# Moving the head means one convolution block later, and the closing multiplications to ScalarE and VectorE, in a hybrid GLA and short-convolution block on eight cores

## The chip, the cores and the metric

One Trainium2 chip, eight cores, one launch. Each core computes 512 of the 4096 positions of the output, and nothing is exchanged between cores. A core has five engines with a queue each: TensorE (PE in the profile; PEld is its weight loads), VectorE (DVE), ScalarE (ACT), GpSimd (POOL) and SyncE (SP, which issues the DMAs). Each queue runs in order, and engines wait for each other by semaphores. The metric is device time in microseconds of the slowest core.

## The reference

One layer, in float32:

```python
n = rmsnorm(h, norm_w);  z = n @ w_in
q, k, v, g_gla, a_low, cb, cc, cu, g_conv = split(z)
log_a = log_sigmoid(a_low @ w_alpha_up + b_alpha) / 16
o_gla = gla_chunked(q / 8, k, v, log_a)          # 4 heads, chunks of 64
y_gla = rmsnorm(o_gla per head, gla_norm_w) * silu(g_gla)
y_conv = cb * conv3(cc * cu, conv_w, conv_b) * silu(g_conv)
h = h + concat(y_gla, y_conv) @ w_out
gate = sigmoid(h @ w_ple_gate + b_ple_gate)
h = h + gate * (p @ w_ple)
return rmsnorm(h, final_norm_w)
```

## The kernel before

Products keep float32 accuracy by splitting each factor into a high and a low part: ScalarE copies the high part (WH, YH, HH), VectorE or GpSimd subtracts it from the raw value for the rest (WL, YL, HL, HSQL), and TensorE adds three products per slice of 128 rows (`three`, L515 to L517). A product of one weight tile over 512 positions is 24 such matmuls into one of eight PSUM banks.

A core first runs through the 3584 positions ahead of its own in 14 steps to get its starting state (up to some 250 us), then turns to its own positions: q, keys, values, states, the gates g0 to g3, then four convolution blocks j = 0 to 3, then eight out tiles, eight ple tiles, and the gate tiles with the closing norm.

Order is written out by hand, one queue per engine. The bank of every product and the order in which a bank is reused stand in a table (`psum_uses`). `fill(name)` makes TensorE wait until the last content of that bank was read; `wait_filled` makes a reader wait for the product. The 40 weight tiles pass through a ring of five slots: SyncE loads tile n once the last product with tile n - 5 is filled, then ScalarE (`w_high`, L830) and GpSimd (`w_low`, L448) split it.

A convolution block j on TensorE is cc (two halves with a halo of two positions), cu (the same), gc, cb. ScalarE copies cc to ccs, VectorE multiplies it by cu, runs the three taps (cv), multiplies by Silu of gc (ScalarE, sgc) and by cb into y_raw. Into blocks 0 and 1 the attention heads are threaded, in pairs n = 0 to 3: `head_pair(n)` on TensorE reads the states (bank o n), ScalarE squares it (`head_square`, hsq), VectorE splits the square (`split_head_square`, HSQH and HSQL), `head_mean(n)` (L705, L706) averages it on TensorE into bank stat n, ScalarE takes Ln and Exp of that (`head_root`, rt, L986 and L989), and VectorE multiplies rt, the heads, the norm weight and the gate into y_raw (`gla_out`). Banks: o0 and o1 lie in 6 and 7, stat0, then o2 in 1, stat1, then o3 in 2, stat2 and stat3 in 6 and 7. The products of the blocks go round banks 3, 4, 5, 0; cc1's first half and gc1 both lie in 5. Ahead of a function whose table is not loaded stands a table load on ScalarE (ACT_TABLE_LOAD).

The closing part: gate tiles 0 to 4 run over all 512 positions, 5 to 7 first over one half of the positions, then over the other (gate5a, 6a, 7a, gate5b, 6b, 7b). For each: sigmoid on ScalarE (sig, L1116), two operations on VectorE (`mix`: times ple, plus res), square on ScalarE (out_sq, L1124). Tiles 0 to 5 get their norm weight from ScalarE (a copy with a scale, res, L830), and their squares are added on VectorE (acc); tiles 6 and 7 get the weight later on VectorE. After gate5b TensorE forms the mean of the first half (`out_mean`, L734 and L737), ScalarE takes its root (`out_root`, r_out, L1129 and L1131), and VectorE multiplies six tiles by it (L1156; tiles 6 and 7 with the weight, L1159), GpSimd the other two (L500); SyncE stores the half in three pieces (L431). At the end the same for the second half.

## Time and profile before

| what | before |
|---|---|
| median of 3 runs | 500.12 us (499.93 to 501.19) |
| the profiled execution | 499.06 us |
| its span, slowest core (core 0) | 497.3 us |
| spans of the eight cores | 497.3, 495.9, 496.5, 495.0, 494.4, 496.9, 494.9, 493.4 us |
| busy on core 0: PE, DVE, ACT, POOL | 468.5, 271.3, 263.5, 152.0 us |
| mean granted TensorE clock, cores | 0.973 to 0.987 |

The span runs from the first to the last instruction of a core; the execution has some time around it. Busy time says which engine has the most work; what ends late is read from waits and timelines of a stretch. In a timeline each row is one instruction, or several alike in a row: start, duration, engine, line, output and inputs, and in brackets how long the engine had idled in front of it and who released it. Matmul rows overlap, since matmuls are pipelined.

### The profile page before, as it was taken

To read this page: it belongs to the slowest core of one execution; us is meant where nothing else is said; L and a number is where in the kernel's file an instruction comes from. 1 tells how busy PE (TensorE), PEld (TensorE's weight loads), DVE (VectorE), ACT (ScalarE), POOL (GpSimd) and SP (SyncE) were. 2 spreads that over 40 slices of the span, in tenths; PEclk is the share of its full clock that TensorE was granted. 3 is DMA by queue.
4 is the path that set the end of the run, shared out by engine and by line. 5 is a ranking of instruction groups with operands and counts; after the bars stand their busy time and mean duration, and the time that the engine had idled before them with its cause. 6 is when DMAs were issued, how large, how long until landed. Compare 5 with 4: busy or idle time off the path is not lost. (4 is left out here: it accounts for less than half of the span.)

```text
span 497.3 us, 7089 instructions; the slowest of 8 cores (493.4 to 497.3 us)
## 1 busy us (share of the span) xinstructions
PE 468.5 (94%) x2766; PEld 413.1 (83%) x2766; DVE 271.3 (55%) x384; ACT 263.5 (53%) x458; POOL 152.0 (31%) x87
## 2 busy tenths in 40 slices
PE   5789899999999999999999999779999999999992
PEld 5778799999999998798988898769898888888981
DVE  4778888899999966824133131377413111006655
ACT  2576988777777765563013221768432222544463
POOL 2100000111111112955001331284675576724201
PEclk8779999999999999999999999999999999999997
DMA  7999778576653218110002248222233322242004
GB/s 188 324 292 285 229 220 262 184 210 209 206 169 123 86 45 257 43 42 2 1 0 86 86 116 262 50 80 87 84 86 90 123 84 86 84 128 84 2 0 169
DMA packets 15713, 64.22 MB, mean 129 GB/s; under 512 B 1632, under 2 KB 3904, under 8 KB 11712
## 3 DMA queue, kind: packets, MB, share of 16 engines
q1 hardware_dynamic: 15680, 63.77, 42.1%
q8 instruction: 22, 0.36, 0.3%
q14 instruction: 11, 0.09, 0.1%
HBM read 61.67 MB, written 2.10 MB: 128 GB/s over the span
## 5 line engine op out<-in xcount | busy, mean ns | idle before, releaser
L448 POOL TENSOR_TENSOR WL<-w_raw,WH 128x1024 fp32r<-128x1024 f32 x40 | 98.3, 2469 | 190.2 <-ACT WH L830 190.2
L515 PE MATMUL bank<-NH,WH 128*128 128x512 f32 (+2 forms) x240 | 80.9, 337 | 2.2 <-issue 2.2
L516 PE MATMUL bank<-NL,WH 128*128 128x512 f32 (+2 forms) x240 | 80.3, 335 | 0.0
L517 PE MATMUL bank<-NH,WL 128*128 128x512 f32 (+2 forms) x240 | 80.2, 334 | 0.0
L515 PE MATMUL bank<-KAH,XTH 128*128 128x272 f32 x224 | 67.4, 301 | 4.8 <-POOL XTL L448 4.2
L516 PE MATMUL bank<-KAL,XTH 128*128 128x272 f32 x224 | 67.3, 301 | 0.0
L517 PE MATMUL bank<-KAH,XTL 128*128 128x272 f32 x224 | 66.9, 299 | 0.0
L830 ACT ACTIVATE WH<-w_raw 128x1024 fp32r<-128x1024 f32 x40 | 41.5, 1056 | 37.1 <-DMA w_raw<-w_tiles_dram 37.1
L515 PEld LDWEIGHTS bank<-NH,WH 128*128 128x128 f32 x240 | 45.2, 188 | 7.6 <-issue 2.7
L515 PEld LDWEIGHTS bank<-KAH,XTH 128*128 128x128 f32 x224 | 44.8, 200 | 5.6 <-issue 5.2
L517 PEld LDWEIGHTS bank<-NH,WL 128*128 128x128 f32 x240 | 45.2, 188 | 4.9
L516 PEld LDWEIGHTS bank<-NL,WH 128*128 128x128 f32 x240 | 45.3, 189 | 4.7
L515 PE MATMUL bank<-XH,KDH 128*128 128x512 f32 x112 | 46.2, 413 | 0.3 <-DVE XL L1156 0.3
L516 PEld LDWEIGHTS bank<-KAL,XTH 128*128 128x128 f32 x224 | 44.7, 199 | 0.4
L517 PEld LDWEIGHTS bank<-KAH,XTL 128*128 128x128 f32 x224 | 44.6, 199 | 0.0
L516 PE MATMUL bank<-XL,KDH 128*128 128x512 f32 x112 | 44.1, 394 | 0.0
L517 PE MATMUL bank<-XH,KDL 128*128 128x512 f32 x112 | 44.1, 393 | 0.0
L1156 DVE TENSOR_TENSOR XL<-x_raw,XH 128x1024 fp32r<-128x1024 f32 x28 | 38.4, 1378 | 1.2 <-ACT XH L830 1.1
L448 POOL TENSOR_TENSOR NL<-xo,NH 128x514 fp32r<-128x514 f32 x8 | 11.7, 1465 | 86.7 <-ACT NH L830 86.7
L1156 DVE TENSOR_TENSOR XTL<-xt_raw,XTH 128x1024 fp32r<-128x1024 f32 (+1 forms) x28 | 32.9, 1174 | 0.2
L843 ACT ACTIVATE squares<-x_raw 128x1024 bf16<-128x1024 f32 x28 | 29.5, 1054 | 5.6 <-issue 3.1
L515 PE MATMUL bank<-HH,WH 128*128 128x256 f32 (+1 forms) x88 | 29.6, 336 | 0.0
(176 smaller groups left out, 980.4 us busy)
## 6 DMA issues: line engine op xcount, KB each, us to landing
w_raw<-w_tiles_dram SPq DMA_DIRECT2D x40, 512.0 KB, 3.8
x_raw<-x_pre_dram SPq DMA_DIRECT2D x13, 1024.0 KB, 6.6
xt_raw<-xt_pre_dram SPq DMA_DIRECT2D x12, 1024.0 KB, 6.7
xo<-x_own_dram SPq DMA_DIRECT2D x2, 1028.0 KB, 10.8
own_tok<-x_tok_dram SPq DMA_DIRECT2D x2, 1024.0 KB, 10.1
wv_raw<-w_v_dram SPq DMA_DIRECT2D x1, 2048.0 KB, 13.9
res<-x_own_dram SPq DMA_DIRECT2D x1, 2048.0 KB, 15.5
ka_raw<-w_ka_dram SPq DMA_DIRECT2D x4, 272.0 KB, 6.3
```

The lines of the kernel that those rows point to most:

```text
L448: pool.tensor_tensor(out_ap, raw_ap, hi_ap.bitcast(F32), ALU.subtract).then_inc(done, 1)
L515: nc.tensor.matmul(out_ap, hi, rhs_hi, start=start, stop=False)
L516: nc.tensor.matmul(out_ap, hi, rhs_lo, start=False, stop=False)
L517: return nc.tensor.matmul(out_ap, lo, rhs_hi, start=False, stop=stop)
L830: return nc.scalar.activation(out_ap, in_ap, ACT.Copy, **kw)
L843: nc.scalar.activation(squares[:], x_raw[p % 4][:, t], ACT.Square, accum_out=ssq[:, t:t + 1]).then_inc(x_sq, 1)
L1156: return nc.vector.tensor_tensor(out_ap, a, b, op)
```

## The change

Blocks. TensorE now runs head pairs 0 and 1 in block 0 as before, but means 0 and 1 between cc1 and cu1, head pairs 2 and 3 between gc1 and cb1, means 2 and 3 between cc2 and cu2. ScalarE runs Ln of both pairs, then Exp of both (`head_log` is split off `head_root`), in blocks 1 and 2 ahead of Silu. VectorE runs `gla_out` in blocks 1 and 2 ahead of the taps, and the split of squares 2 and 3 after conv(1). The y splits follow: the groups are (0), (1, 2, 3), (4, 5, 6), (7) instead of (0, 1, 2), (3, 4, 5), (6), (7).

Closing part. ScalarE scales all eight tiles by the norm weight. VectorE alone multiplies by r_out, in three operations for each half, over 4, 2 and 2 tiles; of the first half only the one over 4 tiles comes ahead of the last two mixes. GpSimd's part and the semaphore pool_out are gone; there are still six stores, each behind one of the operations.

```diff
-POOL_TILES = 2
+OUT_TILES = (slice(0, 4), slice(4, 6), slice(6, 8))
...
+        Y_GROUPS = ((0,), (1, 2, 3), (4, 5, 6), (7,))
...
-                for tiles, made, count in ((slice(POOL_TILES, middle), out_made, (KT - POOL_TILES) * half + middle - POOL_TILES),
-                                           (slice(0, POOL_TILES), pool_out, POOL_TILES * (half + 1)),
-                                           (slice(middle, KT), out_made, (KT - POOL_TILES) * (half + 1))):
-
-                    sp.wait_ge(made, count)
+                for i, tiles in enumerate(OUT_TILES):
+
+                    sp.wait_ge(out_made, len(OUT_TILES) * half + i + 1)
                     sp.dma_start(out[:, tiles, cols], res[:, tiles, cols]).then_inc(out_stored, 16)
...
-            for half, cols in enumerate(TAIL):
-                pool.wait_ge(out_rstd, 2 * half + 2)
-                for m in range(POOL_TILES):
-                    pool.wait_ge(h2_scaled, m + 1)
-                    pool.tensor_tensor(res[:, m, cols], res[:, m, cols], r_out[:, cols], ALU.mult).then_inc(pool_out, 1)
...
                 halo_tile(first + CC, f"cc{j}")
-                if j < 2:
-                    head_pair(2 * j)
+                if 0 < j < 3:
+                    head_mean(2 * j - 2)
+                    head_mean(2 * j - 1)
+                if j == 0:
+                    head_pair(0)
                 halo_tile(first + CU, f"cu{j}")
-                if j < 2:
-                    head_pair(2 * j + 1)
+                if j == 0:
+                    head_pair(1)
                 in_tile(first + GC, f"gc{j}")
-                if j < 2:
-                    head_mean(2 * j)
+                if j == 1:
+                    head_pair(2)
+                    head_pair(3)
                 in_tile(first + CB, f"cb{j}")
-                if j < 2:
-                    head_mean(2 * j + 1)
...
-                if j < 2:
-                    head_square(2 * j)
-                    head_square(2 * j + 1)
+                if 0 < j < 3:
+                    head_log(2 * j - 2)
+                    head_log(2 * j - 1)
+                    head_root(2 * j - 2)
+                    head_root(2 * j - 1)
+                if j == 0:
+                    head_square(0)
+                    head_square(1)
                 gc_silu(j)
+                if j == 1:
+                    head_square(2)
+                    head_square(3)
...
+            def final_scale(m, half, cols):
+
+                act.wait_ge(h2_sq, step_count(m, half))
+                copy(res[:, m, cols], res[:, m, cols], scale=vec[:, V_FIN + m:V_FIN + m + 1]).then_inc(h2_scaled, 1)
...
-                if m < KT - 2:
-
-                    act.wait_ge(h2_sq, step_count(m, half))
-                    copy(res[:, m, cols], res[:, m, cols], scale=vec[:, V_FIN + m:V_FIN + m + 1]).then_inc(h2_scaled, 1)
+                if (m, half) == (KT - 1, 1):
+                    final_scale(KT - 2, half, cols)
+                final_scale(m, half, cols)
...
-                if j < 2:
-                    split_head_square(2 * j)
-                    split_head_square(2 * j + 1)
+                if j == 0:
+                    split_head_square(0)
+                    split_head_square(1)
+                if 0 < j < 3:
+                    gla_out(2 * j - 2)
+                    gla_out(2 * j - 1)
...
-                if j < 2:
-                    gla_out(2 * j)
-                    gla_out(2 * j + 1)
+                if j == 1:
+                    split_head_square(2)
+                    split_head_square(3)
...
-            def scale_out(half):
-
-                cols = TAIL[half]
+            def scale_out(half, i):
+
+                cols, tiles = TAIL[half], OUT_TILES[i]
                 dve.wait_ge(out_rstd, 2 * half + 2)
...
+                dve.wait_ge(h2_scaled, step_count(tiles.stop - 1, half))
+                tt(res[:, tiles, cols], res[:, tiles, cols],
+                   r_out[:, cols].unsqueeze(1).broadcast_to([P, tiles.stop - tiles.start, OWN // 2]), ALU.mult).then_inc(out_made, 1)
...
                 if (m, half) == (WHOLE_GATES, 1):
-                    scale_out(0)
-            scale_out(1)
+                    scale_out(0, 0)
+            for half, i in ((0, 1), (0, 2), (1, 0), (1, 1), (1, 2)):
+                scale_out(half, i)
```

How the rows stand on the engines. On ScalarE, from the end of block 0 into block 1, before (rt0 and rt1 are the roots of pairs 0 and 1 out of banks 1 and 2, ccs the copies of cc1, WH4 and WH0 weight copies):

```order
L986 ACT_TABLE_LOAD
L986 ACTIVATE rt0_95<-bank1,eps 128x512 [waits bank_filled1]
L989 ACT_TABLE_LOAD
L989 ACTIVATE rt0_95<-rt0_95 128x512 [waits bank_read1]
L986 ACT_TABLE_LOAD
L986 ACTIVATE rt1_96<-bank2,eps 128x512 [waits bank_filled2]
L989 ACT_TABLE_LOAD
L989 ACTIVATE rt1_96<-rt1_96 128x512 [waits bank_read2]
L830 ACTIVATE YH_76<-y_raw_77 128x512 [waits bank_read4]
L830 ACTIVATE YH_76<-y_raw_77 128x512 [waits y_made] x2
L830 ACTIVATE ccs_87<-bank5 128x258 [waits bank_read0,bank_read5,bank_filled5]
```

and now:

```order
L825 ACTIVATE YH_76<-y_raw_77 128x512 [waits bank_read4]
L825 ACTIVATE ccs_87<-bank5 128x258 [waits bank_read0,bank_read5,bank_filled5]
L825 ACTIVATE ccs_87<-bank0 128x256 [waits bank_read0,bank_read5,bank_filled0]
L825 ACTIVATE WH4_120<-w_raw4_110 128x1024 [waits w_loaded4]
L825 ACTIVATE WH0_116<-w_raw0_106 128x1024 [waits w_loaded0]
L981 ACT_TABLE_LOAD
L981 ACTIVATE rt0_95<-bank1,eps 128x512 [waits bank_filled1]
L981 ACTIVATE rt1_96<-bank2,eps 128x512 [waits bank_filled2]
L986 ACT_TABLE_LOAD
L986 ACTIVATE rt0_95<-rt0_95 128x512 [waits bank_read1]
L986 ACTIVATE rt1_96<-rt1_96 128x512 [waits bank_read2]
L968 ACT_TABLE_LOAD [waits bank_read4]
```

The run of Ln and Exp has moved behind the copies of cc1 and two weight copies, with two loads instead of four, and ahead of Silu (sgc).

On VectorE in block 1, before (u is cc times cu, cv the taps, HSQH and HSQL the split of squares 2 and 3, y_raw from rt a head output):

```order
L1156 TENSOR_TENSOR u<-ccs,bank 128x258 [waits bank_filled3,bank_read0,bank_read5]
L1156 TENSOR_TENSOR u<-ccs,bank 128x256 [waits bank_filled4]
L1290 CAST HSQH_126<-hsq_91 128x512 [waits o_sq,bank_filled1,bank_read4,bank_read3]
L1156 TENSOR_TENSOR HSQL_93<-hsq_91,HSQH_126 128x512 [waits o_sq_hi]
L1290 CAST HSQH_127<-hsq_92 128x512 [waits bank_filled2,o_sq]
L1156 TENSOR_TENSOR HSQL_94<-hsq_92,HSQH_127 128x512 [waits o_sq_hi]
L1333 TENSOR_SCALAR cv<-u,vec 128x512
L1159 SCALAR_TENSOR_TENSOR cv<-u,vec,cv 128x512 [waits cv_step] x2
L1156 TENSOR_TENSOR cv<-cv,sgc 128x512 [waits cv_step,bank_read5]
L1156 TENSOR_TENSOR y_raw<-cv,bank 128x512 [waits bank_filled0,cv_step]
L1156 TENSOR_TENSOR y_raw<-rt_95,bank 128x256 [waits o_rstd]
```

and now, behind the same two u rows and most of the eight rows of head pairs 0 and 1:

```order
L1165 SCALAR_TENSOR_TENSOR y_raw<-y_raw,vec,sg 128x256 [waits bank_read4]
L1342 TENSOR_SCALAR cv<-u,vec 128x512
L1165 SCALAR_TENSOR_TENSOR cv<-u,vec,cv 128x512 [waits cv_step] x2
L1162 TENSOR_TENSOR cv<-cv,sgc 128x512 [waits cv_step,bank_read5]
L1162 TENSOR_TENSOR y_raw<-cv,bank 128x512 [waits bank_filled0,cv_step]
L1296 CAST HSQH_126<-hsq_91 128x512 [waits bank_filled1,o_sq]
L1162 TENSOR_TENSOR HSQL_93<-hsq_91,HSQH_126 128x512 [waits o_sq_hi]
L1296 CAST HSQH_127<-hsq_92 128x512 [waits bank_filled2,o_sq]
L1162 TENSOR_TENSOR HSQL_94<-hsq_92,HSQH_127 128x512 [waits o_sq_hi]
L1162 TENSOR_TENSOR u<-ccs,bank 128x258 [waits bank_filled5,bank_read4,bank_read3]
L1162 TENSOR_TENSOR u<-ccs,bank 128x256 [waits bank_filled0]
```

The splits have moved from in front of the taps to behind the last multiplication of the block, and the head outputs of pairs 0 and 1 now stand in front of the taps.

On VectorE at the end of the program, before (sig rows and the res rows after them are the last two mixes):

```order
L1156 TENSOR_TENSOR res<-res,r_out 128x256 [waits h2_scaled,out_rstd]
L1156 TENSOR_TENSOR res<-res,r_out 128x256 [waits h2_scaled] x3
L1159 SCALAR_TENSOR_TENSOR res<-res,vec,r_out 128x256 [waits h2_sq] x2
L1156 TENSOR_TENSOR sig_129<-sig_129,ple_sb 128x256 [waits bank_read5,bank_read2]
L1156 TENSOR_TENSOR res<-res,sig_129 128x256 [waits mixed]
L1156 TENSOR_TENSOR sig_130<-sig_130,ple_sb 128x256 [waits bank_read0,bank_read6]
L1156 TENSOR_TENSOR res<-res,sig_130 128x256 [waits mixed]
L1156 TENSOR_TENSOR res<-res,r_out 128x256 [waits h2_scaled,out_rstd]
L1156 TENSOR_TENSOR res<-res,r_out 128x256 [waits h2_scaled] x3
L1159 SCALAR_TENSOR_TENSOR res<-res,vec,r_out 128x256 [waits h2_sq] x2
```

and now:

```order
L1162 TENSOR_TENSOR res<-res,r_out 128x4x256 [waits h2_scaled,out_rstd]
L1162 TENSOR_TENSOR sig_129<-sig_129,ple_sb 128x256 [waits bank_read5,bank_read2]
L1162 TENSOR_TENSOR res<-res,sig_129 128x256 [waits mixed]
L1162 TENSOR_TENSOR sig_130<-sig_130,ple_sb 128x256 [waits bank_read0,bank_read6]
L1162 TENSOR_TENSOR res<-res,sig_130 128x256 [waits mixed]
L1162 TENSOR_TENSOR res<-res,r_out 128x2x256 [waits h2_scaled,out_rstd] x2
L1162 TENSOR_TENSOR res<-res,r_out 128x4x256 [waits h2_scaled,out_rstd]
L1162 TENSOR_TENSOR res<-res,r_out 128x2x256 [waits h2_scaled,out_rstd] x2
```

The last mixes have moved forward past the multiplications of four tiles of the first half, and each half is three operations.

## Rows read from the trace of the kernel before

**Rows 1.** Spans of all cores.

```profile
core 0: 497.3 us, clock 0.980
...
core 5: 496.9 us, clock 0.973
```

**Rows 2.** Waits of TensorE on core 0, 280 to 498: total us, times, longest.

```profile
PE bank L737 <- ACT out_sq L1124: 3.0, 2, 2.2
PE bank L515 <- issue: 2.2, 1, 2.2
PE bank L697 <- ACT rt L986: 2.0, 1, 2.0
PE bank L705 <- DVE HSQL L1156: 1.5, 1, 1.5
```

**Rows 3.** The same view of core 5.

```profile
PE bank L697 <- ACT rt L986: 1.2, 1, 1.2
```

**Rows 4.** Window of core 5: busy us (x) of PE, PEld, DVE, ACT, POOL; clock, DMA, GB/s.

```profile
323.00:328.00 5.00, 4.28 (x12) 3.45 (x13) 2.28 (x3) 4.98 (x8) 5.00 (x4) 0.66 0.08 34
```

**Rows 5.** Timeline of ScalarE, core 0, blocks 0 and 1.

```profile
311.35 1.06 ACT L830 ACTIVATE WH<-w_raw 128x1024 fp32r<-128x1024 f32 x1 [9.55 <-DMA w_raw<-w_tiles_dram]
312.43 1.28 ACT L986 ACT_TABLE_LOAD   x1
313.72 0.69 ACT L986 ACTIVATE rt<-bank,eps 128x512 f32<-128x512 f32 x1
...
323.94 0.64 ACT L830 ACTIVATE ccs<-bank 128x258 f32<-128x258 f32 x2
```

**Rows 6.** Timeline of TensorE, core 0, blocks 0 and 1.

```profile
300.52 0.40 PE L515 MATMUL bank<-NH,WH 128*128 128x512 f32 x1
...
306.56 0.28 PE L515 MATMUL bank<-NH,WH 128*128 128x258 f32 x1
...
314.46 1.16 PE L697 MATMUL bank<-q_diag,hist 128*128 128x128 f32 x8 [2.00 <-ACT rt L986]
```

**Rows 7.** Timeline of VectorE, core 0, blocks 0 and 1.

```profile
296.31 0.69 DVE L1156 TENSOR_TENSOR HSQL<-hsq,HSQH 128x512 fp32r<-128x512 f32 x1
...
321.12 1.73 DVE L1159 SCALAR_TENSOR_TENSOR y_raw<-y_raw,vec,sg 128x256 f32<-128x256 f32 x2
...
331.47 0.41 DVE L1290 CAST HSQH<-hsq 128x512 fp32r<-128x512 f32 x1
331.92 2.92 DVE L1156 TENSOR_TENSOR HSQL<-hsq,HSQH 128x512 fp32r<-128x512 f32 x1
```

**Rows 8.** Timeline of GpSimd, core 0, block 1.

```profile
320.90 1.27 POOL L448 TENSOR_TENSOR YL<-y_raw,YH 128x512 fp32r<-128x512 f32 x1 [6.07 <-ACT YH L830]
...
331.90 2.40 POOL L448 TENSOR_TENSOR WL<-w_raw,WH 128x1024 fp32r<-128x1024 f32 x1 [0.90 <-ACT WH L830]
```

**Rows 9.** Timeline of ScalarE, core 0, closing part.

```profile
480.79 0.51 ACT L830 ACTIVATE res<-res,vec 128x256 f32<-128x256 f32 x1
...
484.86 0.48 ACT L1116 ACTIVATE sig<-bank,vec 128x256 f32<-128x256 f32 x1
```

**Rows 10.** Timeline of VectorE, core 0, closing part.

```profile
486.80 0.41 DVE L1156 TENSOR_TENSOR sig<-sig,ple_sb 128x256 f32<-128x256 f32 x1
...
490.66 2.49 DVE L1156 TENSOR_TENSOR res<-res,r_out 128x256 f32<-128x256 f32 x4 [2.19 <-ACT r_out L1131]
493.07 0.87 DVE L1159 SCALAR_TENSOR_TENSOR res<-res,vec,r_out 128x256 f32<-128x256 f32 x2
```

**Rows 11.** DMA issues: count, KB each, median us to landing.

```profile
out_dram<-res SPq DMA_DIRECT2D x4, 256.0 KB, 2.5
out_dram<-res SPq DMA_DIRECT2D x2, 512.0 KB, 2.9
```

**Rows 12.** VectorE groups by shape, 0 to 280: count, busy us, mean ns, idle before.

```profile
L1156 DVE TENSOR_TENSOR XTL<-xt_raw,XTH 128x1024 fp32r<-128x1024 f32 x26 | 31.5, 1212 | 0.1
```

**Rows 13.** Weight tile loads (line 382), 280 to 340: landing.

```profile
DMA to landing us min/median/max: 3.7/4.2/11.1
```

More of the change, by code:

```diff
@@ L422, in _ @@
                     sp.dma_start(res[:], x_own[:, :, HALO:]).then_inc(res_loaded, 16)
[L424 removed]
             for half, cols in enumerate(TAIL):
[L426 to L430 removed]
+                for i, tiles in enumerate(OUT_TILES):
+                    sp.wait_ge(out_made, len(OUT_TILES) * half + i + 1)
                     sp.dma_start(out[:, tiles, cols], res[:, tiles, cols]).then_inc(out_stored, 16)
[L432 removed]
+            sp.wait_ge(out_stored, 16 * 2 * len(OUT_TILES))
         @block.gpsimd
@@ L485, in _ @@
                     w_low(n)
-                for n in ((0, 1, 2), (3, 4, 5), (6,), (7,))[j]:
+                for n in Y_GROUPS[j]:
                     y_low(n)
@@ L987, in head_root @@
                 last_read(mm, f"stat{n}")
+            def head_root(n):
                 wait_read(act, f"stat{n}")
@@ L1084, in _ @@
                 w_high(first + 1)
-                if j < 2:
-                    head_square(2 * j)
-                    head_square(2 * j + 1)
+                if 0 < j < 3:
[6 more added lines that the diff above has]
+                    head_square(1)
                 gc_silu(j)
+                if j == 1:
+                    head_square(2)
+                    head_square(3)
                 w_high(first + 2)
                 w_high(first + 3)
-                if j < 2:
-                    head_root(2 * j)
-                    head_root(2 * j + 1)
-                for n in ((0, 1, 2), (3, 4, 5), (6,), (7,))[j]:
+                for n in Y_GROUPS[j]:
                     y_high(n)
@@ L1472, in sum_squares @@
                     tt(acc[:, cols], acc[:, cols], out_sq[m % 2][:, cols], ALU.add).then_inc(acc_made, 1)
-            def scale_out(half):
-                cols = TAIL[half]
+            def scale_out(half, i):
+                cols, tiles = TAIL[half], OUT_TILES[i]
                 dve.wait_ge(out_rstd, 2 * half + 2)
-                for m in range(POOL_TILES, KT):
-                    if m >= KT - 2:
-                        dve.wait_ge(h2_sq, step_count(m, half))
-                        mm = stt(res[:, m, cols], res[:, m, cols], vec[:, V_FIN + m:V_FIN + m + 1], r_out[:, cols],
-                                 ALU.mult, ALU.mult)
-                    else:
-                        dve.wait_ge(h2_scaled, sum_count(m, half))
-                        mm = tt(res[:, m, cols], res[:, m, cols], r_out[:, cols], ALU.mult)
-                    mm.then_inc(out_made, 1)
+                dve.wait_ge(h2_scaled, step_count(tiles.stop - 1, half))
+                tt(res[:, tiles, cols], res[:, tiles, cols],
+                   r_out[:, cols].unsqueeze(1).broadcast_to([P, tiles.stop - tiles.start, OWN // 2]), ALU.mult).then_inc(out_made, 1)
             for m, half, cols, name in gate_steps():
```

7 lines of the change are left out of this document (2 added, 5 removed).

## The prediction

> **What bounds the kernel now.** I read three views in this order. The spans of the cores come first, because the time is that of the slowest core: core 0 with 497.3 us, core 5 close behind with 496.9 [rows 1]. Second, who waited for whom on TensorE, the engine that is busy nearly all the time, from 280 us on: on core 0 four lines [rows 2]. Ahead of 280 us the change touches nothing. The line of the out_sq wait belongs to the closing part. The other three lie inside convolution blocks 0 and 1: 2.2 us before the third product of block 1 (gc1, called "issue"), 2.0 us before head_pair(2), 1.5 us before head_mean(2), 5.6 us together (2.17 + 2.00 + 1.45 in the timeline). Between 340 us and the closing part TensorE has no further wait on core 0, so apart from the end these three are all there is to win. Third, the timelines around them.
>
> Why the three exist. ScalarE copies the weight tile that landed at 311.35 and then runs load, Ln, load, Exp twice; a load takes 1.28 us, and Ln starts as soon as it ends, at 313.72 [rows 5]. Head_pair(2) needs bank 1, which that Ln reads, so TensorE starts it only at 314.46 [rows 6]. The four loads and two copies that wait for VectorE push the copies of cc1 out to 323.94 [rows 5]; gc1 uses the bank that the first of them frees, so its "issue" wait is a wait for ScalarE. The third is VectorE's: a rest (HSQL) that takes 0.69 us alone takes 2.92 when it starts with a GpSimd subtraction of 2.40 [rows 7, 8]; it seems to stand until that one ends.
>
> Core 5 has the same gc1 line and 1.2 us before head_pair(2) [rows 3], no third wait; but from 323 to 328 us its mean granted clock is 0.66 of full speed, that is the lower level of 1.2 GHz for a part of it, right behind the gc1 wait [rows 4]. That costs 0.34 x 5 = 1.7 us. Core 5 thus loses 2.2 + 1.2 + 1.7 = 5.1 us in the same place.
>
> **The change part by part.**
>
> Middle: what TensorE asks for, and when. The products keep their lengths: cb0 from 300.52 and the two mean multiplications behind it last until cc1 starts at 306.56, 6.0 us, of which I put 0.5 on the means; cc1 with its halo takes 5.9, since the wait that ends at 314.46 is 2.00 long [rows 6]. So I reckon 5.6 for a whole tile, 5.9 for a halo tile, 1 us for a head pair. The new order from 300.0: cb0 to 305.6, cc1 to 311.5, two means to 312.4, cu1 to 318.3, gc1 to 323.9, both head pairs to 325.9, cb1 to 331.5, cc2 to 337.4, then means 2 and 3.
>
> ScalarE against this. The tile at 311.35 lands then in any case (its load stands behind the 2 MB load of res on the queue). Its copy 1.06 [rows 5], one y copy of half the columns (some 0.6), the cc1 copies 0.65 [rows 5]: the banks are free at 313.7, asked for at 318.3; the 2.2 us wait goes, with 4.6 us to spare. Then two weight copies; the second tile is loaded once cc1's end frees its slot at 311.5, lands some 4.2 us later (median of nine loads [rows 13]) and is copied by 316.8. A load of 1.28 and two Ln of 0.69: both stat banks are read by 319.4, asked for at 323.9; the 2.0 us wait goes, 4.5 to spare. A load and two Exp end by 322.1, the Silu load by 323.4, before gc1 is there. Of eight loads around Ln and Exp four go, 5.1 us of ScalarE time; none of it counts itself, since only the three waits are on TensorE's path.
>
> VectorE against this. The eight operations of the head outputs, the dearest of them 1.73 us a pair [rows 7], run from 322.1 to about 325.4, the taps of conv(1) behind them to 328.4; this was idle time, and cb1 is due only at 331.5. New is that the splits of squares 2 and 3 stand behind the last multiplication of conv(1), done at 332.2. Alone they take 2 x (0.41 + 0.69) = 2.2 us [rows 7], so 334.4, 3 us early. But GpSimd then works off a weight rest (2.40) and three y rests of 1.27 [rows 8], until about 336; if each VectorE operation gets in only between two of these, the last ends at 336.6, 0.8 early. Bounds for this new wait: 0, and one more full stand of 2.92 [rows 7]. Nearest is the case of 0.8 us to spare; I take 0.4 us for what I misplace. The y copies 1 to 3 move one block later; their reader out0 starts after 370 us: nothing.
>
> Block 2 has the same pattern with nothing new in front of a TensorE step but means 2 and 3. Sum of the middle: core 0 gains 5.6 (491.7), core 5 5.1 (491.8, now the slowest), less 0.4. From the slowest before, 497.3, to 492.2: **5.1 us**. The lower bound is 3.4 less 0.4 (core 5's clock stays as it was), the upper 5.5.
>
> Closing part, ScalarE. Two scales of 0.51 [rows 9], for tiles 6 and 7 of the first half, now stand in front of the root. With the hand-over that is 1.1 us: the sigmoid of tile 6, second half, moves from 484.86 [rows 9] to 486.0; and as a table load of 1.28 lies ahead of it and ahead of that r_out, r_out of the first half moves from 483.6 to 484.7. TensorE's closing mean gets the square of tile 7 half a microsecond later, inside the same delay.
>
> VectorE gives it back. Before, it did six multiplications for the first half and so came to the last mixes at 486.80 [rows 10], 1.5 us after their sigmoid was ready. Now only one multiplication, over four tiles, stands there. No row shows it; the nearest is a two-input operation over as many columns, 1024: 1.21 us [rows 12] (0.7 if it cost no more than 512 columns, 2.5 if it cost as the four that stand there now [rows 10]). It ends at 485.9, before the sigmoid at 486.4. The mixes end at 488.1 instead of 488.5. The two multiplications over two tiles (0.7 each, as 512 columns [rows 7]) run until 489.5, and the second root is not there before 490.8: 0.2 later than before, because two more scales lie beside the mean of 0.8 us. Then 1.2 + 0.7 + 0.7 = 2.6 us, where the page shows 490.66 to 493.94 [rows 10], 3.3. So the last tile is ready at 493.4, 0.5 earlier; and the last store is 256 KB, which lands in 2.5 us, not 512 KB in 2.9 [rows 11]. GpSimd's four closing multiplications went beside VectorE's and cost nothing to drop; the stores are six as before on a queue that has nothing else. Sum: **0.9 us** gained. Bounds: 1.0 lost (ScalarE's 1.1 counts in full, VectorE's time comes out as before), 2.4 gained (the 1.5 us of waiting mixes and all else).
>
> A scale costs ScalarE 0.51 us [rows 9], while VectorE's form that scales on the way costs 0.87 / 2 = 0.44 [rows 10]. The Trainium skill, page "ScalarE: Activation LUTs", section "Rules for kernel authors", says that multiplications belong on VectorE and not on ScalarE; for the single operation these rows agree. By that rule the four new scales are a move the wrong way, and the total would be that of rival B instead of mine.
>
> **The sum.** The profiled execution took 499.06 us, 1.76 more than its slowest core's span; 497.3 - 5.1 - 0.9 + 1.76 = 493.1. It lies 1.06 below the median of the three runs, 500.12, so against that median I forecast 500.12 - 6.0 = **494.1 us**.
>
> **Rivals.**
>
> A. VectorE's splits come late. For it: the old 1.5 us wait was just this, and block 1 now has three GpSimd y rests beside them. Against: 0.8 us of margin even if every operation stands. Price: 2.9 us of new wait instead of 0.4, and behind it the clock may fall as on core 5, 1.7: 494.1 + 2.5 to 4.2 = 496.6 to 498.3.
>
> B. ScalarE carries the end. For: the closing chain runs through ScalarE's sigmoids and squares, and gets longer by two scales. Against: before, VectorE's six multiplications ended 1.5 us after the sigmoid they kept waiting. Price 0.9 + 1.0 = 1.9: 496.0.
>
> C. Slower: a weight tile in front of the logarithms. Both Ln now stand behind the copy of the tile loaded at 311.5, and the head pairs stand in the middle of TensorE's block. If that tile lands L after its load, both Ln are done at 315.2 + L; TensorE waits once L is over 8.7. The longest landing in the stretch is 11.1 [rows 13], of the tile behind the load of res. At 11.1: 2.4 us before head_pair(2); the Exps end at 329.0, head outputs and taps at 335, the splits behind GpSimd at about 344 where cc2 ends at 339.8, another 4 us; with the clock falling behind both, 2 x 1.7. That is 9.8 us against a gain of 5.1 + 0.9 and the 0.4 already counted: about 503.5. From L of some 10.3 on the kernel is slower than before. Against: at 311.5 the load of res is through, since the tile behind it has landed at 311.35.
>
> D. No change: the time comes back because another core, or the gate weights that are loaded at the end of the ple products, set the end. For: the time is a maximum over eight cores, and my sum has two. Against: those loads wait for TensorE and move with it, and cores 0 and 5 lose as much in the same place by different sums. 499 to 500.5.
>
> **How the numbers follow.** Forecast 0.72 (492.2 to 495.9), A 0.12, B 0.07, C 0.04, D 0.05. The range takes in the bounds of both terms, from 500.12 - 5.5 - 2.4 = 492.2, and reaches over B to nearly all of A, 498.0; C and D stay out. Faster by over 0.3% (under 498.6; about what a measurement of this kernel can tell from no change) are the forecast, B and A: 0.90; same, D with a rest: 0.06; slower, C: 0.04.
>
> **What would show it.** In the profile after: no TensorE wait at gc1 or before head_pair(2); one run of load, Ln, Ln, load, Exp, Exp in each of blocks 1 and 2; means 2 and 3 with 0 to 1 us of wait; full granted clock from 280 to 480 us on all cores; r_out of the first half about 1 us later against the end of the gate products, the last three multiplications 2.6 us together. I am wrong if a TensorE wait of over 2 us stands anywhere in blocks 1 to 3, or if the stretch from the last gate product to the last store has grown.

## The result and the profile after

The changed kernel takes **493.83 us** (median of four runs, 492.76 to 495.35), the kernel before beside it 500.14: a ratio of 0.988, 95% interval 0.986 to 0.990, 6.3 us gained. The forecast was 494.1, 6.0 gained. The same kernel once more, on another chip (e8 below), gave 494.07 us, ratio 0.988 (0.985 to 0.991). Times are medians of the executions in which no cores ran at a lowered granted clock; in the first set of experiments, e1 to e4, cores 0 to 3 did so in every run, the kernel before included, and there I compare cores 4 to 7 alone.

The spans of all cores first, as in [rows 1]:

```profile
core 0: 490.3 us, clock 0.982
core 1: 488.5 us, clock 0.986
core 2: 492.3 us, clock 0.974
core 3: 488.0 us, clock 0.980
core 4: 488.3 us, clock 0.986
core 5: 490.3 us, clock 0.984
core 6: 488.3 us, clock 0.990
core 7: 489.9 us, clock 0.979
```

In this execution the slowest core is core 2, which was not among the two that the prediction worked with. Its first convolution matmul starts at 283.6 us, against 279.8 to 281.3 on the others: it lost that in the early part, which the change doesn't touch. So the slowest span fell only from 497.3 to 492.3 here. By the mean over the eight cores the spans went from 495.5 to 489.5, 6.0 us.

The waits of TensorE on core 0 from 280 us on, where [rows 2] has four lines, are now one:

```profile
PE bank L730 <- ACT out_sq L1126: 3.6, 2, 2.1
```

That is the wait of the closing means for the squares (line 737 before). Gc1, head_pair(2) and mean 2 are gone from the list, here and on the other seven cores; on core 5, which had 1.2 us there [rows 3], this line too is the only one. The window of core 5 in which the clock had been 0.66 [rows 4] is at full speed, as is the whole stretch from 280 to 480 us on all eight cores. Core 5 (start:end, busy us of PE, PEld, DVE, ACT, POOL with counts, granted clock, DMA share, GB/s):

```profile
280.00:340.00 60.00, 60.00 (x402) 54.92 (x401) 18.80 (x30) 23.62 (x33) 28.18 (x14) 1.00 0.41 132
323.00:328.00 5.00, 5.00 (x32) 4.36 (x31) 3.66 (x7) 2.74 (x4) 0.83 (x1) 1.00 0.35 108
```

ScalarE's timeline through block 1 (core 2, whose block 0 starts 2.4 us later than that of core 0 in [rows 5]; start, duration, engine, line, operation; in brackets the idle time ahead and what ended it):

```profile
310.99 1.06 ACT L825 ACTIVATE WH<-w_raw 128x1024 fp32r<-128x1024 f32 x1 [6.83 <-DMA w_raw<-w_tiles_dram]
...
313.93 0.39 ACT L825 ACTIVATE ccs<-bank 128x256 f32<-128x256 f32 x1 [1.08 <-PE bank L510]
...
317.48 1.06 ACT L825 ACTIVATE WH<-w_raw 128x1024 fp32r<-128x1024 f32 x1 [2.22 <-DMA w_raw<-w_tiles_dram]
318.56 1.28 ACT L981 ACT_TABLE_LOAD   x1
319.85 1.27 ACT L981 ACTIVATE rt<-bank,eps 128x512 f32<-128x512 f32 x2
321.13 1.28 ACT L986 ACT_TABLE_LOAD   x1
322.43 1.15 ACT L986 ACTIVATE rt<-rt 128x512 f32<-128x512 f32 x2
```

The tile that comes late is still late: it is the first row, with 6.83 us of idle time ahead, and lands 8.4 us after its load (10.6 on core 0), where the median is 3.5. But no logarithm stands behind it any more. The copy of cc1 now waits for TensorE (1.08 us) instead of the other way round, and both logarithms run behind the next tile.

Means 2 and 3 are the place where the prediction put a new wait of 0.4 us. VectorE, GpSimd and TensorE there, core 2:

```profile
334.15 0.42 DVE L1296 CAST HSQH<-hsq 128x512 fp32r<-128x512 f32 x1
334.61 1.66 DVE L1162 TENSOR_TENSOR HSQL<-hsq,HSQH 128x512 fp32r<-128x512 f32 x1
336.19 1.52 DVE L1296 CAST HSQH<-hsq 128x512 fp32r<-128x512 f32 x1
337.74 1.66 DVE L1162 TENSOR_TENSOR HSQL<-hsq,HSQH 128x512 fp32r<-128x512 f32 x1
...
334.21 4.64 POOL L446 TENSOR_TENSOR YL<-y_raw,YH 128x512 fp32r<-128x512 f32 x3
...
339.55 0.47 PE L698 MATMUL bank<-HSQH,MEAN_V 128*128 128x512 f32 x1
```

The last split ends at 337.74 + 1.66 = 339.40, and TensorE starts mean 3 at 339.55, 0.15 us later. That is no slack: in e3 below, where TensorE stands waiting for the same split, it also starts 0.15 us after the split's end. The last multiplication of mean 2 and the first of mean 3 are 0.30 us apart, where those of means 0 and 1, whose splits are long done, are 0.23 apart. So the new wait is there but costs only about 0.1 us, and nothing is left to spare.

**By stage.** From the first convolution matmul to the first output matmul, TensorE took 100.6 to 102.3 us on the eight cores before, 101.4 on average; now it takes 96.0 on each of them. That is **5.4 us** of the 6.0. The rest is the closing part. These times count from the first output matmul (376.81 us on core 0 of the changed kernel), each a mean over the eight cores of one profiled execution; the third column is e7, below:

| us after the first output matmul | before | after | e7 |
|---|---|---|---|
| last gate product starts its last matmul | 101.0 | 101.4 | 100.9 |
| root of the first half done | 99.3 | 100.3 | 99.3 |
| root of the second half done | 106.6 | 106.4 | 105.7 |
| last multiplication done | 109.9 | 108.9 | 108.2 |
| end (last store landed) | 113.3 | 112.7 | 112.0 |
| from last multiplication to end | 3.46 | 3.83 | 3.85 |

By this table the closing part gave 0.65 us. ScalarE and VectorE there, core 0, where [rows 9, 10] stood:

```profile
475.88 1.28 ACT L1155 ACT_TABLE_LOAD   x1
477.18 0.47 ACT L1136 ACTIVATE r_out<-bank,eps 128x256 f32<-128x256 f32 x1
477.69 0.42 ACT L1138 ACTIVATE r_out<-r_out 128x256 f32<-128x256 f32 x1
478.12 1.28 ACT L1118 ACT_TABLE_LOAD   x1
479.42 0.84 ACT L1118 ACTIVATE sig<-bank,vec 128x256 f32<-128x256 f32 x2
...
478.14 1.23 DVE L1162 TENSOR_TENSOR res<-res,r_out 128x1024 f32<-128x1024 f32 x1 [2.36 <-ACT r_out L1138]
479.92 0.43 DVE L1162 TENSOR_TENSOR sig<-sig,ple_sb 128x256 f32<-128x256 f32 x1 [0.56 <-ACT sig L1118]
...
484.16 2.43 DVE L1162 TENSOR_TENSOR res<-res,r_out 128x1024 f32<-128x1024 f32 x3 [1.35 <-ACT r_out L1138]
```

VectorE now waits 0.56 us for the sigmoid, where the mixes used to come 1.5 us after it; the four-tile multiplication takes 1.23 us, and the last three take 2.43 together (3.3 before). The last two stores of core 0, issued at 486.0 and 486.6 behind one of 512 KB at 485.4, land 3.2 and 3.3 us later (count, KB each, median us):

```profile
out_dram<-res SPq DMA_DIRECT2D x2, 256.0 KB, 3.2
```

Stores of this size took 2.5 us before, at the median [rows 11]. In the changed kernel itself the two 256 KB stores of the first half, also issued 0.6 us apart but 2.8 us behind the one of 512 KB, land after 2.3 and 2.5 us. The issue of the last store takes 0.75 us where the others take 0.37 to 0.41.

### The profile page after: what moved, and what is told of

Same layout as the page of the kernel before. It is cut to its first block, busy times and chain, and to the rows that moved or that the text cites. A ratio compares the mean times of both kernels' runs of the same rounds, so it can differ in the third digit from the quotient of the medians.

```text
span 492.3 us, 7081 instructions; the slowest of 8 cores (488.0 to 492.3 us)
## 1 busy us (share of the span) xinstructions
PE 469.5 (95%) x2766; PEld 414.3 (84%) x2766; DVE 262.3 (53%) x378; ACT 260.1 (53%) x458; POOL 149.2 (30%) x83
## 4 chain that ended last, share of the span: by engine, by line
PE 76%; DVE 8%; ACT 7%; DMA 3%; issue 3%; SPq 2%; DVEq 0%; ACTq 0%
PE bank L508 24%; PE bank L509 24%; PE bank L510 24%; DMA xt_raw<-xt_pre_dram 2%; DVE sig L1162 2%; DVE XL L1162 2%; PE bank L575 1%; DVE res L1162 1%; ACT sig L1118 1%; ACT out_sq L1126 1%; DMA w_raw<-w_tiles_dram 1%; ACT WH L825 1%; PE bank L690 1%; PE bank L564 1%; PE bank L555 1%
```

## The experiments

**e1 and e11: the blocks alone.** The changed kernel with the closing part of the kernel before.

```diff
-OUT_TILES = (slice(0, 4), slice(4, 6), slice(6, 8))
+POOL_TILES = 2
...
-                final_scale(m, half, cols)
+                if m < KT - 2:
+                    act.wait_ge(h2_sq, step_count(m, half))
+                    copy(res[:, m, cols], res[:, m, cols], scale=vec[:, V_FIN + m:V_FIN + m + 1]).then_inc(h2_scaled, 1)
...
-                    scale_out(0, 0)
+                    scale_out(0)
...
```

Expected of e1:

> The four convolution blocks as in the changed kernel, the closing part as in the kernel before. My theory puts most of the gain in blocks 0 and 1: 5.1 us were forecast, and in the changed kernel's trace the stretch from the first convolution matmul to the first matmul of the output tiles lasts 96.0 us on every core against 100.6 to 102.3 before, while TensorE has no wait in it. So this kernel should give 4.6 to 6.0 us of the 6.3, about 495 us. Rival: the closing part carries more than I reckoned (my upper bound was 2.4 us); then this kernel gives only about 4 us, 496 us.

Measured: cores 4 to 7 are 4.6 us faster than those of the kernel before (490.8 against 495.4, means over 8 and 10 runs). Expected of the repeat:

> The changed blocks with the old closing part once more, beside its counterpart. In the first pair the four undisturbed cores were 4.6 us faster than the kernel before by their mean; the kernel with only the load of res moved, whose blocks take the same 95.9 us, was 5.2 us faster by the mean of all cores. Expected: 5.2 us, 495.1 us. If it is under 4.5 us, the closing part brings more than 1 us.

Measured: 493.95 us against 499.54, ratio 0.990 (0.987 to 0.993), 5.6 us by the medians, 4.8 by the mean over all cores. In e11, and on cores 4 to 7 in e1, the blocks last 96.0 us. So 4.6 to 5.6 us, the lion's share, is the blocks'; the rival of a large closing gain falls.

**e2 and e12: the closing part alone.** The kernel before with only the closing part of the changed one (the diff above the other way round, on the old blocks).

> The convolution blocks as in the kernel before, the closing part as in the changed kernel. Forecast: 0.9 us gained, 499.2 us. What the trace of the changed kernel suggests: from the last gate matmul to the end it is about 1.0 us shorter, but from the first output matmul to the last gate matmul it is up to 0.7 us longer (core 0: 102.45 us against 101.74), which leaves 0.3 to 0.6 us gained, 499.5 to 499.8 us. Rival (ScalarE carries the end): 1.0 us lost, 501.1 us. In every case the closing mean of the first half should show the longer wait for out_sq of tile 7, 1.5 to 2 us, at the place where the kernel before has under 1 us.

Measured: cores 4 to 7 gain 0.05 us by their mean. The waits in the blocks stand, though not all three on every core: on cores 4 to 7 gc1 waits 2.1 to 2.2 us, head_pair(2) 0.6 to 1.2 on three, mean 2 1.4 on two. The repeat:

> The old blocks with the changed closing part once more. Forecast 0.9 us gained; by the other runs (5.7 us for the whole change less 5.2 for the blocks, means over the cores) 0.5 us: 499.8 us. In the first pair the four undisturbed cores showed no gain at all, 0.05 us; if that holds, 500.3 us, and the whole change's gain is the blocks' alone.

Measured: 499.11 us against 499.54, ratio 1.000 (0.998 to 1.002); 0.4 us gained by the mean over all cores, whose error is 0.2. In its trace the part behind the first output matmul lasts 112.4 us on average, against 113.2 in e11, which has the old closing part on the same chip; on cores 4 to 7 of e2 and e1 the two are alike, 112.8 and 112.9. So the times put the closing part at 0.05 to 0.4 us and the traces between nothing and 0.8, all under the forecast of 0.9, and it is too little for the time of the slowest core to show. ScalarE does not carry the end by itself: nothing is lost.

**e3: the delay without the grouping.** The changed kernel with four loads in each of blocks 1 and 2 instead of two.

```diff
                 if 0 < j < 3:
                     head_log(2 * j - 2)
-                    head_log(2 * j - 1)
                     head_root(2 * j - 2)
+                    head_log(2 * j - 1)
                     head_root(2 * j - 1)
```

> The changed kernel, but in blocks 1 and 2 ScalarE goes Ln, Exp, Ln, Exp, so that four table loads stand there and not two. If it is the delay by one block that takes the waits away, as I hold (both logarithms had 4.5 us to spare at the head pairs), two more loads of 1.28 us change nothing on TensorE in block 1 and the time stays within 0.3 us of the changed kernel, 493.5 to 494.4 us. One place is narrow: the last split of square 3 on VectorE ended only some 0.2 us before means 2 and 3 were asked for, and the head outputs would come about 1.3 us later than now; they have idle time ahead of them, but if they have not, means 2 and 3 wait up to 1 us and the time is up to 1 us more. Rival: grouping is what pays; then the two loads return at the third product of block 1 as 2.2 us of wait, 496 us or more.

Measured: cores 4 to 7 gain 4.0 us, 0.6 less than e1, which moreover lacks the new closing part. The stage is plainer: the blocks last 97.2 us on cores 6 and 7 and 97.9 and 98.1 on cores 4 and 5, against 96.0. No wait is back at gc1 or the head pairs, but the narrow place gave way. Splits on VectorE and the wait on TensorE, core 7:

```profile
338.45 1.65 DVE L1162 TENSOR_TENSOR HSQL<-hsq,HSQH 128x512 fp32r<-128x512 f32 x1
...
340.25 0.47 PE L698 MATMUL bank<-HSQH,MEAN_V 128*128 128x512 f32 x1 [1.17 <-DVE HSQL L1162]
```

On the four cores mean 3 waits 0.2, 0.3, 1.1 and 1.2 us. So the delay does most of it, and the grouping is needed for the last 1.2 us (cores 6 and 7): it keeps the splits at the edge of mean 3. My "change nothing" was wrong, the bound "up to 1 us" about right. On cores 4 and 5 another thing adds to it: from 305 to 320 us the granted clock there is 0.81 to 0.82, the same as on core 0 in this run, with TensorE busy throughout and no wait ahead, which this edit doesn't explain.

**e4: the grouping without the delay.**

```diff
...
                 if j < 2:
-                    head_root(2 * j)
-                    head_root(2 * j + 1)
+                    head_log(2 * j)
+                    head_log(2 * j + 1)
+                    head_root(2 * j)
+                    head_root(2 * j + 1)
```

> The kernel before, where each pair of logarithms stands ahead of its pair of roots at the old place: two loads fewer a block, 2 x 1.28 = 2.56 us of ScalarE, and nothing moved to another block. My theory: the wait of 2.0 us ahead of head_pair(2) stays, since the first Ln starts as before behind the copy of the weight tile that lands at 311.35; the wait of 2.2 us ahead of the third product of block 1 goes, since the copies of cc1 come 2.56 us earlier; the wait of 1.5 us at mean 2 stays or changes by less than 1 us. So 2 to 3.5 us gained, 496.6 to 498.1 us. Rival (grouping alone is the whole cause): all waits go, 495 us. Rival (only the tile counts): no gain, 500.1 us.

Measured: 1.9 us gained on cores 4 to 7, slightly under the range. Waits of TensorE on core 6:

```profile
PE bank L697 <- ACT rt L986: 1.5, 1, 1.5
PE bank L705 <- DVE HSQL L1160: 1.4, 1, 1.4
PE bank L515 <- issue: 0.6, 1, 0.6
```

The wait at gc1 shrank from 2.2 to 0.6 and not to nothing, since ahead of the copies of cc1 ScalarE then stood 3.3 us for VectorE's head outputs. Mean 2 waits 1.4 to 1.5 us on all four cores; head_pair(2) still waits on cores 4 and 6, 0.7 and 1.5 us, and not on the other two.

**e5: one load moved, nothing else.** The kernel before, with res loaded behind convolution tile 14.

```diff
                     sp.dma_start(p_raw[:], p_own).then_inc(p_loaded, 16)
+                if n == W_CONV + 14:
+
                     wait_filled(sp, "S0")
                     sp.dma_start(res[:], x_own[:, :, HALO:]).then_inc(res_loaded, 16)
```

> The kernel before with one move: the 2 MB load of res stands on SyncE's queue behind the load of convolution tile 14 instead of tile 6; nothing else is changed. In the kernel before, the tile that ScalarE copies ahead of the first Ln lands 11.1 us after its load, behind res. My theory: without res ahead of it, it lands some 4.2 us after its load, near 304.5 us instead of 311.35, so ScalarE begins its loads, logarithms and roots as soon as the means are there; the wait ahead of head_pair(2) (2.0 us) and the one ahead of the third product of block 1 (2.2 us) go, the one at mean 2 (1.5 us, VectorE's) stays. So the stretch of the blocks takes about 97 to 98.5 us instead of 100.6 to 102.3, and the time is 3 to 4 us lower, 496 to 497 us. Rival (the table loads are the cause by themselves): the wait ahead of the third product stays, 1 to 2 us gained, 498 to 499 us. Rival (a late tile elsewhere): the tile now behind res makes a new wait in block 3, 499 to 501 us.

Measured: **494.76 us** against 500.23, ratio 0.990 (0.987 to 0.992). That is the whole gain of the blocks, more than I expected: the stretch lasts 95.9 us on every core, with all eight table loads still there, and no core has a wait in it. ScalarE on core 0, which starts block 0 2.7 us later than in [rows 5]:

```profile
306.35 1.06 ACT L832 ACTIVATE WH<-w_raw 128x1024 fp32r<-128x1024 f32 x1 [1.89 <-DMA w_raw<-w_tiles_dram]
307.43 1.28 ACT L988 ACT_TABLE_LOAD   x1
308.72 0.69 ACT L988 ACTIVATE rt<-bank,eps 128x512 f32<-128x512 f32 x1
...
318.96 0.64 ACT L832 ACTIVATE ccs<-bank 128x258 f32<-128x258 f32 x2
```

The tile that had 9.55 us of idle time ahead of its copy has 1.89, and the first Ln and the copies of cc1 come 5.0 us earlier, in spite of the later start. Weight tiles land 3.4 to 3.8 us after their load there, where [rows 13] has up to 11.1:

```profile
DMA to landing us min/median/max: 3.4/3.5/3.8
```

And the third wait is gone as well, though VectorE's rest beside GpSimd is nearly as long as before (2.92 in [rows 7]):

```profile
323.82 2.77 DVE L1158 TENSOR_TENSOR HSQL<-hsq,HSQH 128x512 fp32r<-128x512 f32 x1
```

It is early enough now. All three waits thus hung on one transfer.

**e6: the late tile put in the new order's way.** The changed kernel with res right ahead of the tile that the logarithms now stand behind, and no longer behind tile 6.

```diff
             for n in range(RING - 1, N_W):
+                if n == W_CONV + 9:
+                    wait_filled(sp, last_use(n - RING))
+                    wait_filled(sp, "S0")
+                    sp.dma_start(res[:], x_own[:, :, HALO:]).then_inc(res_loaded, 16)
                 load_w(n)
...
-                    wait_filled(sp, "S0")
-                    sp.dma_start(res[:], x_own[:, :, HALO:]).then_inc(res_loaded, 16)
```

> The changed kernel with the 2 MB load of res put directly in front of the load of the tile that stands ahead of the two logarithms of block 1 (convolution tile 9), on the same queue. This makes my rival C happen on purpose. By its working both logarithms are done at 315.2 us + L, where L is the time from that tile's load to its landing, the head pairs are asked for at 323.9, so TensorE waits L - 8.7 there, and means 2 and 3 wait for the squares that come after. At L of 11 us: 2.4 us at the head pairs, about 4 at means 2 and 3, with the clock some 3, in all about 9.4 us above the changed kernel, 503 us; each further us of L adds about one. If the wait for the tile passes on to the end only once, and the squares are not late on top of it, it is 2 to 4 us, 496 to 498 us. If ScalarE's place for the logarithms has more room than I reckoned, no wait stands at the head pairs and the time is that of the changed kernel.

Measured: 507.98 us against 500.23, ratio 1.015 (1.011 to 1.020), slower than before. ScalarE and TensorE on core 3, whose load of the tile is issued at 314.05:

```profile
327.05 1.06 ACT L827 ACTIVATE WH<-w_raw 128x1024 fp32r<-128x1024 f32 x1 [12.35 <-DMA w_raw<-w_tiles_dram]
...
330.16 3.78 PE L692 MATMUL bank<-q_diag,hist 128*128 128x128 f32 x16 [4.67 <-ACT rt L983]
```

L, the time from load to landing, is 13.0 us here and the wait 4.67. Over the eight cores L runs from 11.6 to 14.3 and the wait from 3.25 to 5.99. All eight lie on wait = L - 8.3, where the prediction had L - 8.7. Means 2 and 3 wait another 3.8 us on core 3, and 1.4 to 4.6 on the others. The waits are 8.5 of the 13.8 us by which its blocks grew. For the remaining 5.3 us the windows show a granted clock of 0.73 and 0.71, part of the time at the lower level of 1.2 GHz, behind the first and the second wait:

```profile
330.00:340.00 10.00, 9.84 (x40) 8.65 (x41) 7.10 (x11) 8.90 (x13) 3.47 (x3) 0.73 0.01 2
340.00:350.00 10.00, 6.64 (x51) 6.00 (x50) 9.79 (x7) 2.77 (x5) 9.47 (x5) 0.95 0.35 105
350.00:360.00 10.00, 9.58 (x54) 9.27 (x55) 1.31 (x4) 6.79 (x8) 2.37 (x1) 0.71 0.01 2
```

I had put the clock at 3.4 us for both. On core 0, with L 11.6, the blocks grew by only 7.9 us.

**e7: half of the new scales off ScalarE.**

```diff
...
-                final_scale(m, half, cols)
+                if half == 1 or m < KT - 2:
+                    final_scale(m, half, cols)
...
+                if (half, i) == (0, 2):
+                    for m in (KT - 2, KT - 1):
+                        dve.wait_ge(h2_sq, step_count(m, half))
+                        stt(res[:, m, cols], res[:, m, cols], vec[:, V_FIN + m:V_FIN + m + 1], r_out[:, cols],
+                            ALU.mult, ALU.mult).then_inc(out_made, 1)
+                    return
...
```

> The changed kernel, but tiles 6 and 7 of the first half are not scaled on ScalarE: VectorE multiplies them by weight and root in two operations, in the time in which it waits for the second root. In the changed kernel the two scales of 0.51 us stand on ScalarE between the squares and the sigmoids of tiles 6 and 7, and TensorE waits for the square of tile 7 in the closing mean of the first half; from the first output matmul to the last gate matmul that kernel takes 101.0 to 102.5 us, the kernel with the old closing part 100.7. My theory: these two scales are what the closing part lost against my forecast of 0.9 us. Then this stretch is back at 100.7 to 100.9 us on every core, the root of the first half is there 1 us earlier, and the time is 0.4 to 1.0 us below the changed kernel. Rival (VectorE's two added operations, 0.88 us, delay the last three multiplications): no gain, or up to 0.3 us lost. Rival (the last mean and root set the end whatever stands ahead): the stretch shrinks, but the closing grows by the same.

**e8: the changed kernel beside it.**

> The changed kernel itself, so that the runs beside it have it from the same chip. Expected: 493.8 us as before, 6.3 us below the kernel before, no wait of TensorE in the blocks, and means 2 and 3 with next to no time to spare.

Measured: e7 takes **492.79 us** (ratio 0.985, 0.983 to 0.988), e8 494.07 (0.988). By the mean over cores e7 is 1.0 us ahead, with an error of 0.2. The stage table says where: root of the first half 1.0 us earlier, end of the gate products 0.5 earlier, last multiplication 0.7 earlier, end 0.65. The wait of TensorE for the square of tile 7 in the first closing mean, core 0, is 0.55 us where the changed kernel has 1.52:

```profile
473.71 0.70 PE L730 MATMUL bank<-out_sq,mean_d 128*128 128x256 f32 x2 [0.55 <-ACT out_sq L1126]
```

So two of the four scales cost what they were suspected of. VectorE's two extra operations lie in its wait for the second root (1.51 us of it are still left).

**e9: no delay at all.** The kernel before with res moved as in e5, the closing part of e7, and the last square of tile 6 on VectorE.

```diff
...
-                    square_out(KT - 2, half, cols)
...
+            dve.wait_ge(h2_made, step_count(KT - 2, 1))
+            tt(out_sq[0][:, TAIL[1]], res[:, KT - 2, TAIL[1]], res[:, KT - 2, TAIL[1]], ALU.mult).then_inc(h2_sq, 1)
```

> No delay of the head means and roots at all: the blocks of the kernel before with the load of res behind tile 14, and the changed closing part, in which VectorE scales tiles 6 and 7 of the first half and also makes the last square of tile 6 (0.42 us), beside ScalarE's of tile 7. Theory: the blocks' gain belongs to whatever takes the late tile out of ScalarE's way, so moving one load gives all of it (stretch of the blocks 95.9 us), and the closing gives what it gave with the two scales on VectorE, 0.3 us more since the two last squares no longer stand one behind the other: 492.3 to 492.8 us. Rival: the delay and the grouping give something of their own; then this is 0.5 us or more above the kernel with the delay and the two scales on VectorE, 493.3 us or more.

Measured: 493.3 us against 499.54, ratio 0.987 (0.985 to 0.989). The interval just holds e7's 0.985, and 493.3 is also where I let the rival begin, so the time alone decides nothing; e7 ran on another chip. The stages decide: the blocks last 95.9 us and the part behind them 112.05 on average, e7's 96.0 and 112.02. So the delay brings nothing that moving one load doesn't, and the square on VectorE brought nothing. TensorE's last wait is 1.86 us in both: it ends with the first of ScalarE's squares, which stands behind the table load that follows the last sigmoid, and the second square was already hidden behind the first one's matmuls.

**e10: TensorE kept busy in that wait.**

```diff
+                if half:
+                    wait_read(pe, "gate5a")
+                    for _ in range(5):
+                        nc.tensor.matmul(ps[4][:, 0:P], mean_d[:], mean_d[:], start=True, stop=True)
```

> The run beside it, with five multiplications into an unused bank on TensorE while it waits for the last squares, so that it isn't idle there. In earlier traces the four matmuls of that last mean took 1.13 us on six of eight cores, 1.45 and 1.8 on two, which were among the slower ones. Theory: the clock had fallen in the idle time; kept busy, the four take 1.1 us on every core, and the slowest core gains up to 0.4 us, 492.0 to 492.5 us. Rival: it is not the idle time; nothing changes. Rival: the five last longer than the wait of 1.5 to 1.9 us and delay the mean, up to 0.4 us lost.

Measured: 493.49 us, ratio 0.988 (0.984 to 0.992), a wide interval that holds e9's. The four matmuls take 1.13 us on all eight cores; in e9 they took 1.64 on one, in e7 1.45 and 1.81 on two. That fits a clock that falls in idle time, but one core in e9 is thin evidence, and the time shows nothing. Left open.

## Why the prediction was right, and where it was not

**The total, 494.1 against 493.83: right, with some luck.** The middle was put 0.3 us too small and the closing part 0.25 us too large by the stage table (more by e2 and e12), and the two errors cancel.

**The three waits, 5.1 us: right.** The blocks gave 5.4 us in the trace and 4.6 to 5.6 in e1 and e11. On core 0 they became 6.2 us shorter, 0.6 more than its three waits together. The account of core 5, two waits and a clock that falls behind them, also held: the clock is back at 1.00 with the waits gone. Core 5 was no exception either. Before, cores 3, 4, 5 and 7 have no wait at mean 2 but a mean clock of 0.79 from 320 to 328 us; cores 0, 1, 2 and 6 have the third wait, 1.4 to 1.5 us, and the full clock.

**Their cause: half right.** The prediction named the late tile for head_pair(2), ScalarE's four loads for gc1, and called the third wait "VectorE's". e5 shows that one move of the load of res takes away all three and leaves every table load and every VectorE operation as it was. The loads and the stretched rest cost time only because everything behind the tile was 7.7 us late (9.55 us of idle time ahead of its copy against 1.89). The step that failed is "The third is VectorE's", and with it the weight given to the loads: grouping alone gave 1.9 us (e4), and 1.2 us on top of the delay (blocks of cores 6 and 7 in e3).

**The new wait at means 2 and 3, 0.4 us: about 0.1 us, with nothing to spare** where 0.8 was reckoned. The rows above show the error: the last split ends 0.39 us after mean 2 has started, where it was to end 0.8 us before that. I let VectorE's operations come in only between two of GpSimd's but left GpSimd's own time alone; its y rests take 1.55 us each there, on average, instead of the 1.27 of [rows 8], 0.8 us for the three, since each also waits for VectorE. What saved the forecast is that the last split is needed only at mean 3, half a microsecond after mean 2. In e3 the last split ends 1.3 us later, counted from the first convolution matmul (57.1 against 55.8), and TensorE waits for it. The Trainium skill, page "SBUF — State Buffer", section "SBUF: two separate sides", states that the two engines share a port pair as an exclusive lock, which one instruction holds to its end. This trace agrees: 1.66 less 0.69 is 0.97 us of standing in front of the rest, and both engines pay.

**The closing part, 0.9 us: mis-sized, 0.05 to 0.4 by the times, between nothing and 0.8 by the traces.** The stretch from the last gate product to the end did not grow; it fell from 12.3 to 11.3 us. Inside the sum, most terms held. The root of the first half came 0.9 us later (1.1 forecast), the last three multiplications took 2.43 us (2.6), the last tile was ready 1.0 us earlier (0.5). What failed is "the last store is 256 KB, which lands in 2.5 us, not 512 KB in 2.9". From the last multiplication to the end the time grew by 0.37 us instead of shrinking by 0.4: the last store now comes 0.6 us behind one of 256 KB and 1.2 us behind one of 512 KB, and lands 3.3 us after its issue; the old last store came 1.4 us behind a single one of 256 KB. That the bunching is what lengthens it is my reading; the stores of the same kernel's first half, which come later behind their 512 KB and land in 2.3 and 2.5 us, support it, but no run spaced the last ones out. The words "inside the same delay" for TensorE's closing mean missed too: the gate products end 0.4 us later, and e7 takes that back.

**Rivals.** A (splits late) happened at a price of about 0.1 us instead of 2.9, and e3 shows a costlier form of it. B (ScalarE carries the end) was wrong as a whole, e12 loses nothing, but right for the two scales in front of the first root. There the rule of the Trainium skill, page "ScalarE: Activation LUTs", section "Rules for kernel authors", that a multiplication belongs on VectorE, agrees with e7's 1.0 us; the scales of the second half lie beside TensorE's last mean, and no run here moved them. C (a late tile in front of the logarithms) didn't occur since no 2 MB load stands there; e6 shows its mechanism and its line, 8.3 instead of 8.7. Its price was too low on core 3, by the clock's share, and too high on core 0, where L is nearest to the 11.1 it was worked out for: 7.9 us against 9.8. D was wrong: the other seven cores had lost 4.6 to 6.0 us in the same place and gained them back.

## What to carry to other kernels

When several waits stand close together, look for one late event upstream of them all before costing them one by one: the idle time ahead of one weight copy, 9.55 us, pointed at a 2 MB load right ahead of it on the same DMA queue, and moving that load gave the whole gain of a much larger rearrangement of the blocks. Where an order is changed so that a late transfer no longer matters, write down how late the next one may come (here 8.3 us from load to landing), because that is what a later edit will break; the changed order also leaves the last split no time at all ahead of mean 3. And a transfer's landing time belongs to its place in the queue as much as to its size: read it from a row with the same neighbours.

## What the hardware showed unexpectedly

- A 512 KB load issued right behind a 2 MB load on the same queue landed after 11.6 to 14.3 us (e6), against 3.4 to 3.8 on core 0 without it (e5).
- VectorE and GpSimd stretch each other in turn: a cast of 0.41 us took 1.52, a rest of 0.69 took 1.66, and GpSimd's of 1.27 took 1.55 on average.
- Two 256 KB stores issued 0.6 us apart landed in 2.3 and 2.6 us before, and in 3.2 and 3.3 with one of 512 KB 0.6 us ahead of them.
- The granted clock was 0.81 for 15 us on two cores in e3 behind no wait, so a low clock is no proof of idle time ahead.
- The clock can cost over half as much as the waits behind which it falls: 5.3 us beside waits of 8.5 us on core 3 in e6.
- The early part, the same in all kernels, differs by up to 3.8 us between cores in one execution (first convolution matmul at 279.8 to 283.6 us). In the changed kernel's profile it decides which core is slowest, and it is larger than the closing part's whole effect.
